# Two-layer hybrid transformer step on one core: rotation inside the input projection, attention in head pairs, one reciprocal in the group norm

**Profile.** The page is one execution under the profiler, slowest core; times in us unless marked ns, Lnnn a source line. Parts: engine busy times, 40 slices in busy tenths (PEclk is TensorE's granted clock), DMA queues, the critical chain, the costliest instruction groups (busy, mean ns, idle before and its releaser), DMA issues.

```text
span 2416.0 us, 49938 instructions
## 1 busy us (share of the span) xinstructions
PE 2149.4 (89%) x20674; PEld 1647.8 (68%) x20674; DVE 1158.0 (48%) x1897; ACT 752.6 (31%) x1294; POOL 331.3 (14%) x375
## 2 busy tenths in 40 slices
PE   4999989977998889999779998998699988998996
PEld 3995588857998555555479856886599974554554
DVE  2457766636445522222363676766445462222224
ACT  3323454413323112222142245553232331121221
POOL 0000022200000222222100001222000013232220
PEclk7998999978998999999889988999799989999998
DMA  7334600002335498999652345000033337998976
GB/s 303 120 127 148 246 34 8 3 1 100 118 122 199 161 357 326 353 336 365 239 208 103 136 174 195 4 7 3 27 131 125 132 136 272 351 347 299 361 294 280
DMA packets 69271, 437.97 MB, mean 181 GB/s; under 512 B 23856, under 2 KB 26800, under 8 KB 37424
## 3 DMA queue, kind: packets, MB, share of 16 engines
q1 hardware_dynamic: 37504, 381.94, 41.1%
q0 software_dynamic: 28800, 37.83, 4.8%
q10 hardware_dynamic: 2736, 14.94, 1.5%
HBM read 546.03 MB, written 57.93 MB: 250 GB/s over the span
## 4 chain that ended last, share of the span: by engine, by line
PE 68%; DMA 15%; DVE 10%; issue 3%; ACT 3%; SPq 0%; POOL 0%; ACTq 0%; DVEq 0%; POOLq 0%
PE ps L1482 46%; DMA y_rows<-arena,mat 11%; PE ps L2090 9%; PE ps L2113 5%; PE ps L2077 2%; DMA h_room<-weights 2%; PE ps L2009 2%; DMA arena<-y_rows 1%; PE ps L2028 1%; DVE arena L1246 1%; DVE arena L1158 1%; DVE arena L1413 1%; PE ps L2100 1%; PE ps L1622 1%; DVE W_lo L454 1%
## 5 line engine op out<-in xcount | busy, mean ns | idle before, releaser
L1482 PE MATMUL ps<-arena 64*64 64x64 f32 (+5 forms) x8512 | 384.7, 244 | 55.0 <-issue 19.4
L1482 PEld LDWEIGHTS ps<-arena 64*64 64x64 f32 (+3 forms) x8512 | 317.4, 147 | 114.2 <-issue 49.6
L1482 PE MATMUL ps<-H_hi,W_lo 128*128 128x384 f32 x768 | 266.0, 346 | 50.7 <-ACT arena L822 26.2
L2090 PE MATMUL ps<-arena 128*64 128x256 f32 x1408 | 268.3, 386 | 22.7 <-DMA h_room<-weights 19.0
L1482 PE MATMUL ps<-H_lo,W_hi 128*128 128x384 f32 x768 | 264.1, 344 | 0.0
L1482 PE MATMUL ps<-H_hi,W_hi 128*128 128x384 f32 x768 | 263.9, 344 | 0.0
L454 DVE TENSOR_TENSOR W_lo<-slot,W_hi 128x3072 fp32r<-128x3072 f32 x52 | 174.6, 3359 | 140.5 <-ACT W_hi L448 140.1
L448 ACT ACTIVATE W_hi<-slot 128x3072 fp32r<-128x3072 f32 x52 | 144.2, 2773 | 290.5 <-PE ps L1482 216.8
L2090 PEld LDWEIGHTS ps<-arena 128*64 128x64 f32 x1408 | 155.4, 138 | 101.1 <-issue 25.0
L555 POOL TENSOR_TENSOR arena<-arena,con 128x256 f32<-128x256 f32 x144 | 105.1, 730 | 760.8 <-ACT arena L763 580.6
L1387 DVE COPY arena<-ps 128x512 f32<-128x512 f32 x100 | 69.2, 692 | 269.7 <-DMA y_rows<-arena,mat 207.9
(11 more groups left out here) (288 smaller groups left out, 3804.7 us busy)
## 6 DMA issues: line engine op xcount, KB each, us to landing
slot<-weights SPq DMA_DIRECT2D x130, 1536.0 KB, 6.9
arena<-weights SPq DMA_DIRECT2D x92, 1536.0 KB, 10.3
h_room<-weights ACTq DMA_DIRECT2D x48, 1536.0 KB
branches<-weights ACTq DMA_DIRECT2D x24, 1536.0 KB
arena<-y_rows SPq DMA_DIRECT2D x8, 1536.0 KB, 17.7
slot<-y_rows SPq DMA_DIRECT2D x4, 1536.0 KB, 8.1
mat<-params SPq DMA_DIRECT2D x3, 1664.0 KB, 12.3
h_room<-weights SPq DMA_DIRECT2D x2, 1536.0 KB, 26.3
```

The lines of the kernel that those rows point to most:

```text
L1482: mm = eng.matmul(*args, **kw)
L2090: mm = eng.matmul(ps[o, 2 + i % 2, 0:256], XT[:, i % 2, k, o], w[h][0][:, k * 256:(k + 1) * 256], start=(k == 0), stop=(k == KD - 1))
```

**Starting point.**

| what | value |
|---|---|
| median of three runs | 2410.01 us |
| the profiled execution's own time | 2417.84 us |
| its span in the trace | 2416.0 us |
| PE (TensorE matmuls) busy | 2149.4 us (89%) |
| DVE (VectorE) busy | 1158.0 us (48%) |
| ACT (ScalarE) busy | 752.6 us (31%) |
| mean granted TensorE clock | 0.934 of full speed |
| best slice of the DMA | 366 GB/s |
| one load of a weight slot | 1536 KB, median 6.9 us from issue to landing |

**Reference program.**

```python
def trunk_layer(x, cvec, P, l, ctx=None, rope=None):
    mod = jnp.dot(jax.nn.silu(cvec), P['mod_w'][l]) + P['mod_b'][l]
    ...
    h = rms_norm(x, P['norm1_g'][l]) * (1 + sc1) + sh1
    z = jnp.dot(h, P['w_in'][l])
    q, k, v, su, sv, rkv, xw, xa, xg, gates = split_cols(z, IN_SIZES)
    q = rms_norm(q.reshape(b, t, N_HEADS, HEAD_DIM), P['q_norm'][l])
    k = rms_norm(k.reshape(b, t, N_KV_HEADS, HEAD_DIM), P['k_norm'][l])
    ...
        q = apply_rope(q, cos, sin)      # latent tokens only
        k_lat = apply_rope(k, cos, sin)
    ...
    o_attn = block_attention(q, k_all, v_all)     # softmax(q k^T / 8) v, 8 heads, 2 kv heads
    o_sgu = chunk_sgu(su, sv, P['sgu_norm_g'][l], P['sgu_ws'][l], P['sgu_bs'][l])
    rkv = centred_conv(rkv, P['rwkv_conv'][l])
    ...  # two directions of the delta-rule scan: outs, bonuses
    of = outs[0] + outs[1]
    mu = jnp.mean(of, axis=-1, keepdims=True)                 # per head of 64
    var = jnp.mean(jnp.square(of - mu), axis=-1, keepdims=True)
    on = ((of - mu) * lax.rsqrt(var + GN_EPS)).reshape(b, t, RW) * P['rwkv_ln_g'][l] + P['rwkv_ln_b'][l]
    o_rwkv = (on + (bonuses[0] + bonuses[1]).reshape(b, t, RW)) * g_out
    ...
    merged = (g_a * jnp.dot(o_attn, P['proj_attn'][l])
              + g_s * jnp.dot(o_sgu, P['proj_sgu'][l])
              + g_r * jnp.dot(o_rwkv, P['proj_rwkv'][l]))
    x = x + gt1 * jnp.dot(merged, P['w_out'][l])
    ...  # mixture of 64 experts, top 6, and a shared expert
```

**Change tried.** In the input projection, the norm of queries and keys now ends with chunk 6 and the rotation is done with chunk 7, ahead of the last two chunks; the scaling of the gated unit's values moves there too. Attention goes by 12 pairs of heads: two heads of a pair share one maximum, one reciprocal and one copy; the exponentials are turned unscaled, the values' product puts queries on partitions, and its 128x128 result is scaled by the reciprocal sums there and turned back. All ten modulation chunks of the layer (two were ahead of the loop) now lie inside the loop, one to each of the first ten steps. In the group norm the four sums of squares go to one tile (one row group of 32 to each pair of heads), so that one root and one reciprocal of 128x384 serve all four, and four matmuls spread the result; the centring and what follows is done in place. The low part of the second merge chunk moves ahead of the norm's last steps, and on ScalarE the first gates no longer stand behind the norm's result.

Runs of removed lines are cut where the new lines beside them say what they do; the old ones stand in the listing above.

```diff
+        def spread_bank(j):
+            return (5, 6, 7, 3)[j]
...
-                mod_rows(0, 2)
+                    if c == 6:
+                        eng.wait_ge(z_dve, 16)
+                        for t in range(NT):
+                            do(eng.activation(SSQ, SV[:, t, :], ACT.Square, accum_out=small[:, t:t + 1]))
+                        do(eng.activation(small[:, 4:7], small[:, 0:3], ACT.Sqrt, bias=epscol[:, 0:1], scale=1.0 / 512), sv_root)
...
+                for p in range(HEAD_PAIRS + 2):
+                    if p < HEAD_PAIRS:
+                        n = P if p % NT == 0 else T
+                        eng.wait_ge(s_max, p + 1)
+                        if p >= 3:
+                            eng.wait_ge(pt_filled, p - 2)
+                        for hh in range(2):
+                            do(eng.activation(PM[:, p % 3, hh, 0:n], ps[:, 4 + 2 * (p % 2) + hh, 0:n], ACT.Exp,
+                                              bias=att_small[:, 1, 2 * p + hh:2 * p + hh + 1], scale=HD ** -0.5,
+                                              accum_out=att_small[:, 2, 2 * p + hh:2 * p + hh + 1]), p_exp)
+                    if p >= 2:
+                        w = p - 2
                         n = P if w % NT == 0 else T
                         eng.wait_ge(pt_filled, w + 1)
                         if w >= 2:
                             eng.wait_ge(pv_filled, w - 1)
-                        do(eng.activation(PTS[:, w % 2, 0:n], ps[:, (7, 3)[w % 2], 0:n], ACT.Copy), pt_ready)
+                        do(eng.activation(PTS[:, w % 2, :, 0:n], ps[:, 2:4, 0:n], ACT.Copy), pt_ready)
+                    if p < MOD_B:
+                        mod_rows(p, 0)
...
                 for j in range(QT):
                     eng.wait_ge(gn_ready, 1 + j)
-                    do(eng.activation(E_SQ[:, j, :], E_B[:, j, :], ACT.Square), gn_squared)
-                    if j:
-                        group_root(j - 1)
-                group_root(QT - 1)
-
-                eng.wait_ge(orwkv_ready, QT)
+                    do(eng.activation(E_SQ[:, j, :], o_rwkv[:, j, :], ACT.Square), gn_squared)
+                eng.wait_ge(gn_summed, QT + 1)
+                do(eng.activation(E_RS, ps[:, 4, 0:T], ACT.Sqrt, bias=epscol[:, 2:3], scale=1.0 / HD), gn_root)
                 round_hi(eng, do, S_MERGE + 1)
-                for b, o in enumerate((o_attn, o_sgu, o_rwkv)):
+                for b, o in enumerate((o_attn, o_sgu)):
                     do(eng.activation(O_hi[b][:, :, :], o, ACT.Copy), o_hi_ready)
                 for n in range(KD):
...
+                    if n == 0:
+                        eng.wait_ge(orwkv_ready, QT)
+                        do(eng.activation(O_hi[2][:, :, :], o_rwkv, ACT.Copy), o_hi_ready)
...
-                    if 5 <= c:
-
+                    for j in {4: (0, 1), 5: (2, 3), 6: (4,)}.get(c, ()):
                         eng.wait_ge(qroot_ready, 5)
...
+                        do(eng.reciprocal(RS5[:, j, :], RS5[:, j, :]))
+                    if c == 6:
+                        do(eng.scalar_tensor_tensor(QK[:, 0:4, :], QK[:, 0:4, :], v_("qn"), RS5[:, 0:4, :], ALU.mult, ALU.mult))
+                        do(eng.scalar_tensor_tensor(QK[:, 4, :], QK[:, 4, :], v_("kn"), RS5[:, 4, :], ALU.mult, ALU.mult), qk_normed)
+                    if c == 7:
+                        eng.wait_ge(rot_filled, 5)
+                        for j in range(5):
+                            b, o = 4 + j // 2, (j % 2) * LAT
+                            do(eng.tensor_tensor(SQ5[:, j, CTX:T], QK[:, j, CTX:T], cos, ALU.mult))
+                            do(eng.tensor_tensor(ROT5[:, j, :], ps[:, b, o:o + LAT], sin, ALU.mult))
+                        do(eng.tensor_tensor(QK[:, :, CTX:T], SQ5[:, :, CTX:T], ROT5, ALU.add), qk_ready)
+                    if c == 8:
+                        eng.wait_ge(sv_root, 1)
+                        do(eng.reciprocal(small[:, 8:11], small[:, 4:7]))
+                        for t in range(NT):
+                            do(eng.tensor_scalar(SV[:, t, :], SV[:, t, :], small[:, 8 + t:9 + t], None, ALU.mult), sv_normed)
...
...
+                for p in range(HEAD_PAIRS + 4):
+                    if p < HEAD_PAIRS:
+                        n = P if p % NT == 0 else T
+                        b = 4 + 2 * (p % 2)
+                        eng.wait_ge(s_filled, p + 1)
+                        do(eng.tensor_reduce(att_small[:, 0, 2 * p:2 * p + 2], ps[:, b:b + 2, 0:n], AX, ALU.max))
+                        do(eng.tensor_scalar(att_small[:, 1, 2 * p:2 * p + 2], att_small[:, 0, 2 * p:2 * p + 2], -HD ** -0.5,
+                                             None, ALU.mult), s_max)
+                    if 1 <= p <= HEAD_PAIRS:
+                        w = p - 1
+                        eng.wait_ge(p_exp, 2 * w + 2)
+                        do(eng.reciprocal(att_small[:, 3, 2 * w:2 * w + 2], att_small[:, 2, 2 * w:2 * w + 2]))
+                    if p >= 4 and (p - 4) % NT == 2:
+                        j = (p - 4) // NT
+                        eng.wait_ge(ot_filled, NT * (j + 1))
+                        do(eng.tensor_copy(o_attn[:, j, :], ps[:, 1, P:P + T]), oattn_ready)
+                    if 1 <= p <= MOD_B:
+                        more_mod(p - 1)
+                    if p < HEAD_PAIRS:
+                        convolve(p)
+                    if p == HEAD_PAIRS:
                         for j in range(QT):
                             do(eng.tensor_scalar(KK[:, j, 0:W1], K_[:, j, 0:W1], v_("k_k", j), None, ALU.mult))
                         do(eng.tensor_tensor(KSQ[:, :, 0:W1], KK[:, :, 0:W1], KK[:, :, 0:W1], ALU.mult), kksq_ready)
-                    if u >= 9 and (u - 9) % 6 == 0 and (u - 9) // 6 < 4:
-                        j = (u - 9) // 6
-                        eng.wait_ge(pv_filled, 6 * j + 6)
-                        do(eng.tensor_copy(o_attn[:, j, :], ps[:, j % 2, 0:T]), oattn_ready)
+                    if 3 <= p < HEAD_PAIRS + 3:
+                        w = p - 3
+                        eng.wait_ge(pv_filled, w + 1)
+                        if w >= 2:
+                            eng.wait_ge(ot_filled, w - 1)
+                        do(eng.tensor_tensor(OQ[:, w % 2, :, :], ps[:, 1, 0:P].rearrange("p (h d) -> p h d", h=2),
+                                             att_small[:, 3, 2 * w:2 * w + 2, None].to_broadcast([P, 2, HD]), ALU.mult), oq_ready)
...
-                        do(eng.tensor_tensor(V_[:, j, o:o + b - a], ps[:, 5, a:b], V_[:, j, o:o + b - a], ALU.mult), bonus_done)
+                        do(eng.tensor_tensor(KS[:, j, o:o + b - a], ps[:, 5, a:b], V_[:, j, o:o + b - a], ALU.mult), bonus_done)
...
-                    do(eng.scalar_tensor_tensor(E_B[:, j, :], ps[:, j, 0:T], -1.0 / HD, o_rwkv[:, j, :], ALU.mult,
+                    do(eng.scalar_tensor_tensor(o_rwkv[:, j, :], ps[:, j, 0:T], -1.0 / HD, o_rwkv[:, j, :], ALU.mult,
                                                 ALU.add), gn_ready)
                 take_lo(eng, do, S_MERGE)
+                eng.wait_ge(gn_root, 1)
+                do(eng.reciprocal(E_RS, E_RS), gn_root, 2)
+                take_lo(eng, do, S_MERGE + 1)
                 for j in range(QT):
-                    eng.wait_ge(gn_root, j + 1)
-                    do(eng.reciprocal(E_RS[:, j, :], E_RS[:, j, :]))
-                    do(eng.scalar_tensor_tensor(E_B[:, j, :], E_B[:, j, :], v_("ln_g", j), E_RS[:, j, :], ALU.mult, ALU.mult))
+                    o_ = o_rwkv[:, j, :]
+                    eng.wait_ge(gn_summed, QT + 2 + j)
+                    do(eng.scalar_tensor_tensor(o_, o_, v_("ln_g", j), ps[:, spread_bank(j), 0:T], ALU.mult, ALU.mult))
                     for (a, b), o in zip(GROUPS, (0, 129)):
-                        do(eng.scalar_tensor_tensor(E_B[:, j, a:b], E_B[:, j, a:b], v_("ln_b", j),
-                                                    V_[:, j, o:o + b - a], ALU.add, ALU.add))
+                        do(eng.scalar_tensor_tensor(o_[:, a:b], o_[:, a:b], v_("ln_b", j), KS[:, j, o:o + b - a], ALU.add, ALU.add))
                     eng.wait_ge(outgate_ready, j + 1)
-                    do(eng.tensor_tensor(o_rwkv[:, j, :], E_B[:, j, :], K_[:, j, 0:T], ALU.mult), orwkv_ready)
-
-                take_lo(eng, do, S_MERGE + 1)
+                    do(eng.tensor_tensor(o_, o_, KK[:, j, 0:T], ALU.mult), orwkv_ready)
...
+                    if c == 7:
+                        eng.drain().then_inc(owed.pop(0), 1)
+                        eng.wait_ge(qk_normed, 1)
+                        eng.transpose(ps[:, 7, 0:P], QK[:, 4, 0:CTX], ident).then_inc(turned_filled, 1)
+                        for j in range(5):
+                            matmul(ps[:, 4 + j // 2, (j % 2) * LAT:(j % 2 + 1) * LAT], rot, QK[:, j, CTX:T],
+                                   start=True, stop=True).then_inc(rot_filled, 1)
                 eng.drain().then_inc(owed.pop(0), 1)
...
                 eng.wait_ge(qk_ready, 1)
...
```

(147 more changed lines are left out.)

**Forecast.** TensorE was taken to bound the input projection and merge, waiting in between on VectorE and ScalarE chains; gains of 8, 8 and 11 us make 27 us a layer, 54 in all, giving 2356 us, range 2330 to 2385 us.

**Outcome.** Change in run time: -1.3%.

The changed kernel took 2383.77 us (median of four runs, 2373.69 to 2394.76), the one before 2409.56 us beside it: a recorded ratio of 0.9873 with a 95% interval of 0.9841 to 0.9905 (the two medians alone give 0.9893). That is faster by 26 us or about 1%, about half of the 54 us forecast, and inside the range of 2330 to 2385 us by a little over 1 us; two of the four runs lie above it. The profiled execution took 2394.76 us, span 2393.0 us, mean granted clock 0.932.

The account below looks back on a forecast made before the run.

Parts of the forecast that it names:

- third step: Group norm and first gates: four reciprocals become one, sigmoids no longer wait for the norm's result; 11 us a layer less.
- second step: Attention by pairs: 24 scalings leave the chain, 12 smaller ones enter; 2 us a group less, 8 us a layer.
- First step: Between input projection and scores: norm and rotation run beside chunks 6 to 8, modulation work moves into the loop; 8 us a layer less.
- strongest way to the slower side: Attention loop: ten modulation chunks through two slots wait for weights, some 85 us instead of 62 and two; about 2425 us.

**Why the prediction was right in direction and range, and half wrong in size.**

The main cause of the outcome is the group norm and the first gates of the merge: TensorE no longer waits there for ScalarE's sigmoids and VectorE's reciprocals, and the rest of the change brought nothing that shows beside the spread of the runs. With that part alone in the old kernel the time was 2379.16 us (0.985 of the old one, interval 0.9797 to 0.9903), as good as the whole change (0.9873, 0.9841 to 0.9905). With the rotation and the paired attention alone it was 2411.72 us, a ratio of 0.9997 (0.9969 to 1.0025). That the time lies inside the range of 2330 to 2385 us is partly luck: by the traces the third step brought 6 us a layer more than forecast and made up for part of the second step's failure, and two of the four runs lie above the range.

**Third step, the norm and the gates, forecast 11 us a layer: right in mechanism, too small.** From the scans' last block mask to the first projection matmul the traces show 89.8 and 89.2 us before and 72.3 and 71.9 us after, 17.4 us less a layer. Of that, 15.6 us lie between the first gate matmul and the first projection (41.8 to 26.2 us), where TensorE is now busy without a break at a granted clock of 1.00; before, it was busy for 29.20 us of that stretch at a mean of 0.82. The stretch before, then after (window, length, busy time and instructions of PE, PEld, DVE, ACT and POOL, granted clock, DMA share, GB/s):

```profile
548.90:590.60 41.70, 29.20 (x146) 28.61 (x145) 28.18 (x25) 14.31 (x13) 0.00 (x0) 0.82 0.29 109
548.00:574.20 26.20, 26.20 (x153) 25.40 (x154) 22.59 (x22) 14.69 (x13) 0.00 (x0) 1.00 0.35 126
```

Before, the clock was at the lower of its two levels, 1.2 GHz, from 567.6 to 581.2 us, and TensorE's pause for the sigmoids ended at 575.1 us. So the pause cost more than its own 12.5 us: the prediction took that wait less 1.5 us for the matmuls that spread the result (0.9 us measured) and put nothing for the clock; TensorE's busy time fell from 29.20 to 26.20 us with more matmuls in it, and there lies most of what its 11 us fell short. The 26.2 us are TensorE's own work, and a further gain in the norm has nothing to take there. The 1.9 and 1.6 us gained ahead of the first gate matmul were not taken apart.

**Reciprocals and order share this gain, and the order is the larger part.** The prediction had them as one gain, which holds: with ScalarE's old order put back (sigmoids of the first gates behind the norm's result) the stretch from first gate to first projection took 37.4 us, with three reciprocals put back 32.4 us, and in the kernel before, which has both, 41.8 us. One by one they cost 11.2 and 6.2 us, together 15.6. The norm's change without the new order brings 4.4 us of this stretch. The reason: the first gates' sigmoids need nothing of the norm but stood behind a wait for it in ScalarE's order, and with that order put back alone TensorE waited 8.4 us for them. The low part of the second merge chunk, which also moved ahead of the norm's last steps, was not put back by itself.

**First step, the rotation moved into the projection, forecast 8 us a layer: right in mechanism, its size not isolated.** From the last matmul of the projection to the first maximum 12.6 us went, and the projection grew by 3.1 and 2.0 us; in the first layer the turning and the rotation's matmuls now hold TensorE there from 171.4 to 173.6 us. 9.5 and 10.6 us are left. But the 8 us were meant net of two modulation chunks, 4.2 us of TensorE's time in the old trace, which left this stretch for the attention loop; net of them it is, as an estimate, 5 to 6 us. No run moved the rotation alone.

**Second step, attention by pairs, forecast 8 us a layer less: this one failed.** From the first maximum to the last copy of the output attention took 77.2 and 80.3 us after, against 69.6 us before, so 7.6 and 10.7 us more. The prediction counted scalings that leave VectorE's chain (2 us for each group of six units), and took the modulation chunks in its sum as something that only adds work. The saving is real: without the waits for weights the loop is shorter than the old one, 51.8 against 63.5 us from first to last maximum, though the old one had itself run 15.2 us at half clock behind the pause for the rotation. Two things were missing in the sum, and they took it all back.

- *The weights.* Ten chunks of modulation weights now come through two slots in ten steps, where eight came in 24 shorter ones. With these products reading a tile that is always there, the time from first to last maximum fell from 61.5 to 51.8 us in the first layer and from 63.8 to 53.3 us in the second, with the same instructions otherwise. In the first layer TensorE's recorded wait for a landing in the loop is only 2.5 us; the rest came with the clock, which was at 1.2 of 2.4 GHz for 17.1 us of the loop with the waits (mean 0.86) and not at all without them (1.00). Half of 17.1 us and the 2.5 us make 11 us at most, against 9.7 us measured. The loads themselves went on in that run, at 380 GB/s in the first 29 us of its loop with the clock at 1.00, so it is the waiting and not the traffic. The Trainium skill ("TensorE: Matmul & The Clock Gate", section "HAM oscillation — how this bites in real kernels") tells of a kernel in which waits for loads throttle TensorE's clock, so that the matmuls behind them start at the lower clock too; the trace agrees, with 0.86 against 1.00, though here a single wait was recorded in the loop. Nor does every wait do it: with only the scans' keys moved behind the attention, one pass of the loop had four landing waits of 4.4 us in all, its clock stayed at 1.00, and it took 54.8 us. What decides between the two isn't shown. The prediction had named waits for weights as its strongest way to the slower side, with a load of 6.9 us to each step, some 85 us; they came true at about 10 us a layer, and mostly by the clock, which it had not named.
- *The drain.* Behind the last maximum the loop takes 15.7 and 16.5 us instead of 6.1, and not for want of weights: it is 15.7 and 15.1 us without the waits as well. Values product (2.47 us), scaling by query (0.30 us) and turning back (0.47 us) use one bank, so each pair waits for the one before it; at the end no other work fills these waits, and TensorE's mean clock there is 0.64 and 0.56 (1.00 before). Moving the scans' keys, 3.5 us of VectorE, out of this stretch brought it to 13.4 and 13.2 us. The lower clock is a part of the rest, as an estimate 2.4 us for two values products (1.45 us each at full clock, 2.66 us here); what the waits between the pairs cost wasn't tested.

A third loss is smaller: from the last copy to the scans 3.5 and 5.0 us more. There TensorE's mean clock was 0.73 in both layers instead of 0.81 and 0.83, with the same six modulation chunks through the two slots and a recorded landing wait of about 2 us before and after; with rotation and pairs alone, in a pass with a clock of 0.83, the stretch took 33.1 us, against 33.0 before. That the drain ahead of it lowers the clock is likely, and wasn't tried.

Sum of the first layer's front: +3.1 - 12.6 - 2.0 + 9.6 + 3.5 = +1.6 us; of the second: +5.1 us. Hence no gain from the front, and 2 x 17.4 = 35 us from the norm; 28 us are left when the front's losses are taken off, and 26 us show in the medians.

**The spread.** The paired loop's time from first to last maximum was between 54.8 and 70.4 us in ten passes of five kernels that share it; the old loop's was 63.4 to 64.1 us in four passes. At 70.4 us its clock had been at half speed for 37.5 us on end, at 54.8 us not at all; it goes with the clock, and likely with when the loads land. That this is why the changed kernel's own runs lie 21 us apart isn't shown: 13 runs of the old kernel lie 27 us apart (2397.71 to 2424.79), though its loop hardly varies in the two traces that have it.

**What to carry to other kernels.**

Look on each in-order engine for an instruction that needs nothing of the long wait ahead of it, and move it up: here the order of three sigmoids brought more than three reciprocals of 2.56 us taken away. Before halving the steps of a loop, count what is handed out per step: ten loads of 1536 KB in ten steps made TensorE wait, and the saved VectorE work came back as waits and a lower clock. A longer pipeline of dependent steps is paid at its end, where nothing fills it; count the drain and not only the period.

**What the runs showed of the hardware that was not expected.**

Small waits can cost several times their length: one recorded wait of 2.5 us for weights went with 9.7 us of loop time, as the mean granted clock over the same 432 matmuls was 0.86 instead of 1.00. With rotation and pairs alone the paired loop took 70.4 us in the first layer, and its clock was lower still. That pass, and below it the one of 54.8 us (scans' keys moved behind the attention, second layer), where waits of 4.4 us left the clock at 1.00:

```profile
192.80:263.80 71.00, 63.98 (x431) 41.82 (x432) 36.25 (x86) 24.74 (x65) 0.00 (x0) 0.74 0.62 224
1358.70:1414.20 55.50, 47.30 (x432) 31.61 (x432) 36.26 (x87) 24.74 (x65) 0.00 (x0) 1.00 0.78 286
```

VectorE's and ScalarE's busy times agree to 0.01 us; only TensorE's is longer, 63.98 against 47.30 us. A stretch in which TensorE looks busier can be the same work at half the clock.
